# Two pairs of products run together at the head of token blocks 1 and 2

## The edit

In the up stages (sub-layers 0 and 2) the first two pairs of block 1 (6 and 7) and of block 2 (12 and 13) go through `up_joint`: the chunk is the outer loop, and for each chunk four matmuls are issued, `a` and `b` of both pairs, into four banks. The waits for all four banks stand ahead of the first matmul. In the q and k stage the first q and the first k product of blocks 1 and 2 run in the same manner, two matmuls for each chunk into two banks. The matmuls are the same ones; only their order and the place of the waits differ. Block 0 is unchanged.

```diff
+            def a_bank_free(s, q):
+                if q >= 3:
+                    e.wait_ge(AC.sem, AC["silu", s, q - 3])
+                elif s == 2:
+                    e.wait_ge(AC.sem, AC["yc", 1, 21 + q])
+
+            def b_bank_free(s, q):
+                if q >= 3:
+                    e.wait_ge(DV.sem, DV["h", s, q - 3])
+                elif s == 2:
+                    e.wait_ge(AC.sem, AC["ln", "post", 1, q])
+
+            def up_mm(w, q, half, k):
+                j, mm_, b = pairs[q]
+                col = 256 * half + 128 * mm_
+                return e.matmul(bank(3 * half + q % 3, NB[b]), lhsT=w[:, k, col:col + 128], rhs=uB[b][:, k, :],
+                                start=(k == 0), stop=(k == 7))
+
+            def u_ready(s, b, k):
+                if b == 0 and k % 2 == 1:
+                    e.wait_ge(DV.sem, DV["u", s, 0, k])
+                else:
+                    e.wait_ge(AC.sem, AC["u", s, b, k])
+
+            def up_joint(s, kind, q):
+                j, _, b = pairs[q]
+                w = piece_view(kind, j, 8)
+                for h in range(2):
+                    a_bank_free(s, q + h)
+                    b_bank_free(s, q + h)
+                for k in range(8):
+                    u_ready(s, b, k)
+                    for h in range(2):
+                        for half in range(2):
+                            mm = up_mm(w, q + h, half, k)
+                            if k == 7:
+                                mm.then_inc(MM.sem, MM("up", s, q + h, "ab"[half]))
+
             def up(s, kind):
                 for q, (j, mm_, b) in enumerate(pairs):
                     if mm_ == 0 and b == 0:
                         need_piece(kind, j)
                     w = piece_view(kind, j, 8)
-                    first = q == first_pair[b]
-                    if q >= 3:
-                        e.wait_ge(AC.sem, AC["silu", s, q - 3])
-                    elif s == 2:
-                        e.wait_ge(AC.sem, AC["yc", 1, 21 + q])
+                    if q in (first_pair[1], first_pair[2]):
+                        up_joint(s, kind, q)
+                        continue
+                    if q - 1 in (first_pair[1], first_pair[2]):
+                        if mm_ == 1 and b == 2:
+                            MM.name("piece", kind, j)
+                        continue
+                    a_bank_free(s, q)
                     for k in range(8):
-                        if first:
-                            if b == 0 and k % 2 == 1:
-                                e.wait_ge(DV.sem, DV["u", s, 0, k])
-                            else:
-                                e.wait_ge(AC.sem, AC["u", s, b, k])
-                        mm = e.matmul(bank(q % 3, NB[b]), lhsT=w[:, k, 128 * mm_:128 * mm_ + 128], rhs=uB[b][:, k, :],
-                                      start=(k == 0), stop=(k == 7))
+                        if q == 0:
+                            u_ready(s, b, k)
+                        mm = up_mm(w, q, 0, k)
                     mm.then_inc(MM.sem, MM("up", s, q, "a"))
                     if q == 9:
                         pre(s, 2, 4, 8)
-                    if q >= 3:
-                        e.wait_ge(DV.sem, DV["h", s, q - 3])
-                    elif s == 2:
-                        e.wait_ge(AC.sem, AC["ln", "post", 1, q])
+                    b_bank_free(s, q)
                     for k in range(8):
-                        mm = e.matmul(bank(3 + q % 3, NB[b]), lhsT=w[:, k, 256 + 128 * mm_:256 + 128 * mm_ + 128],
-                                      rhs=uB[b][:, k, :], start=(k == 0), stop=(k == 7))
+                        mm = up_mm(w, q, 1, k)
                     mm.then_inc(MM.sem, MM("up", s, q, "b"))
                     if mm_ == 1 and b == 2:
                         MM.name("piece", kind, j)
@@ -579,23 +612,36 @@
                     if coss[g] is not None:
                         e.wait_ge(DV.sem, DV["cos", coss[g]])
 
+                def unit_mm(idx, g, k):
+                    b, h, w = units[idx]
+                    wt = piece_view(("wq", "wk")[w], 0, 8)
+                    return e.matmul(bank(g % 3, NB[b]), lhsT=wt[:, k, 128 * h:128 * h + 128], rhs=uB[b][:, k, :],
+                                    start=(k == 0), stop=(k == 7))
+
                 for b in range(3):
                     for h in range(4):
                         for w in range(2):
                             idx = 8 * b + 2 * h + w
-                            kind = ("wq", "wk")[w]
                             if b == 0 and h == 0:
-                                need_piece(kind, 0)
-                            wt = piece_view(kind, 0, 8)
-                            bank_free(g)
-                            for k in range(8):
-                                if h == 0 and w == 0:
+                                need_piece(("wq", "wk")[w], 0)
+                            if b == 0 or h > 0:
+                                bank_free(g)
+                                for k in range(8):
+                                    if h == 0 and w == 0:
+                                        e.wait_ge(AC.sem, AC["u", 1, b, k])
+                                    mm = unit_mm(idx, g, k)
+                                mm.then_inc(MM.sem, MM("qk", idx))
+                            elif w == 0:
+                                bank_free(g)
+                                bank_free(g + 1)
+                                for k in range(8):
                                     e.wait_ge(AC.sem, AC["u", 1, b, k])
-                                mm = e.matmul(bank(g % 3, NB[b]), lhsT=wt[:, k, 128 * h:128 * h + 128], rhs=uB[b][:, k, :],
-                                              start=(k == 0), stop=(k == 7))
-                            mm.then_inc(MM.sem, MM("qk", idx))
+                                    for i in range(2):
+                                        mm = unit_mm(idx + i, g + i, k)
+                                        if k == 7:
+                                            mm.then_inc(MM.sem, MM("qk", idx + i))
                             if b == 2 and h == 3:
-                                MM.name("piece", kind, 0)
+                                MM.name("piece", ("wq", "wk")[w], 0)
                             evacs.append((AC, ("qkf", idx)))
                             coss.append(idx if b < 2 else None)
                             g += 1
```

## The computation

```python
def swiglu(u, w_up, w_down):
    a, b = jnp.split(u @ w_up, 2, axis=-1)
    return (jax.nn.silu(a) * b) @ w_down
...
    u = rmsnorm(x, ln_pre[0]) * (1.0 + sc) + sh                    # sub-layer 0
    x = x + 0.5 * gt * rmsnorm(swiglu(u, f1u, f1d), ln_post[0])
...
    u = rmsnorm(x, ln_pre[1]) * (1.0 + sc) + sh                    # sub-layer 1
    mix_out, k, v = mixer(u, w_in, ...)      # starts with q, k, v = u @ w_in
...
    u = rmsnorm(x, ln_pre[2]) * (1.0 + sc) + sh                    # sub-layer 2
    x = x + 0.5 * gt * rmsnorm(swiglu(u, f2u, f2d), ln_post[2])
```

## Baseline

| | |
|---|---|
| timed runs | 954.49, 1065.65, 1087.65 us |
| profiled execution, its own time | not listed apart; the timed run next to it is 954.49 us |
| its span, slowest core (all cores) | 948.7 us (938.6 to 948.7) |
| TensorE matmul busy | 860.2 us, 91% |
| ScalarE, VectorE busy | 427.0 us (45%), 351.4 us (37%) |
| `a` products (L471), idle before them | 213.1 us busy, 14.6 us idle |
| `b` products (L481), idle before them | 214.1 us busy, 0.5 us idle |
| TensorE waits for `u` of ScalarE at L471, at L594 (q and k) | 5.3 us in 9 waits, 4.0 us in 4 |

### One profiled run, no edit

One profiled execution on the slowest core, in us unless ns is written; L12 is line 12 of the kernel. 1 busy time (PEld: TensorE's weight loads), 2 busy tenths in 40 slices (PEclk: granted clock), 3 DMA queues, 4 the chain that ended last, 5 costly groups with the idle time before them and its releaser, 6 DMA issues.

```text
span 948.7 us, 16039 instructions; the slowest of 8 cores (938.6 to 948.7 us)
## 1 busy us (share of the span) xinstructions
PE 860.2 (91%) x5677; PEld 474.6 (50%) x5766; DVE 351.4 (37%) x613; ACT 427.0 (45%) x734; POOL 64.4 (7%) x95
## 2 busy tenths in 40 slices
PE   2199999999999998899999997988999999999994
PEld 0144656555544474455555565443465555554464
DVE  1123312122113456725756573457522212111247
ACT  3155311111124567776888885786531111112332
POOL 2200001000000022320000000000000000000001
PEclk9999999999999999999999997999899999999998
DMA  8992586985920169238020209221066613440013
GB/s 181 169 235 55 86 131 102 153 134 83 139 44 1 45 102 176 102 93 153 2 45 1 46 13 164 48 54 37 1 108 115 108 27 61 93 91 1 23 67 134
DMA packets 19853, 81.15 MB, mean 86 GB/s; under 512 B 4160, under 2 KB 6592, under 8 KB 12992
## 3 DMA queue, kind: packets, MB, share of 16 engines
q0 software_dynamic: 12512, 68.23, 42.7%
q1 hardware_dynamic: 6864, 11.50, 3.4%
q10 hardware_dynamic: 400, 0.39, 0.1%
HBM read 132.60 MB, written 10.49 MB: 151 GB/s over the span
## 4 chain that ended last, share of the span: by engine, by line
PE 77%; ACT 8%; DMA 6%; issue 4%; DVE 4%; POOL 0%; ACTq 0%; DVEq 0%; POOLq 0%
PE ps L521 22%; PE ps L471 18%; PE ps L481 18%; PE ps L700 5%; DMA ring<-up 4%; PE ps L669 3%; PE ps L684 3%; DVE SC L1113 2%; PE ps L594 2%; ACT R L804 2%; DMA ring<-wv 2%; ACT R L998 2%; PE ps L429 1%; PE ps L615 1%; PE ps L440 1%
## 5 line engine op out<-in xcount | busy, mean ns | idle before, releaser
L521 PE MATMUL ps<-R,ring 128*128 128x512 bf16 (+1 forms) x1230 | 228.9, 343 | 1.0
L471 PE MATMUL ps<-R,ring 128*128 128x512 bf16 (+1 forms) x1026 | 213.1, 346 | 14.6 <-DMA ring<-up 7.0
L481 PE MATMUL ps<-R,ring 128*128 128x512 bf16 (+1 forms) x1046 | 214.1, 347 | 0.5
L813 ACT ACTIVATE SC<-ps 128x512 f32<-128x512 f32 (+1 forms) x132 | 69.3, 525 | 269.9 <-PE ps L471 260.2
L1120 DVE TENSOR_TENSOR R<-ps,SC 128x512 bf16<-128x512 f32 (+1 forms) x132 | 79.5, 603 | 283.5 <-PE ps L481 254.8
L521 PEld LDWEIGHTS ps<-R,ring 128*128 128x128 bf16 x1248 | 121.6, 98 | 103.3 <-issue 0.2
L471 PEld LDWEIGHTS ps<-R,ring 128*128 128x128 bf16 x1056 | 103.2, 98 | 103.9 <-issue 20.7
L481 PEld LDWEIGHTS ps<-R,ring 128*128 128x128 bf16 x1056 | 103.9, 99 | 88.5 <-issue 3.7
L841 ACT ACTIVATE SC<-ps 128x512 bf16<-128x512 f32 (+1 forms) x72 | 37.7, 523 | 130.6 <-PE ps L521 123.4
L700 PE MATMUL ps<-R 128*128 128x129 bf16 x800 | 67.7, 224 | 10.3 <-ACT R L998 3.6
L998 ACT ACTIVATE R<-ps,small 128x1024 bf16<-128x1024 f32 x64 | 69.2, 1112 | 14.8 <-PE ps L684 13.4
(11 more groups left out here) (126 smaller groups left out, 558.3 us busy)
## 6 DMA issues: line engine op xcount, KB each, us to landing
ring<-up POOLq DMA_DIRECT2D x22, 1024.0 KB, 15.8
ring<-wmod POOLq DMA_DIRECT2D x18, 1024.0 KB, 14.9
ring<-dn POOLq DMA_DIRECT2D x8, 1408.0 KB, 11.4
yT<-xTs SPq DMA_DIRECT2D x17, 256.0 KB, 2.1
xTs<-xT POOLq DMA_DIRECT2D x4, 1024.0 KB, 21.6
ring<-wc POOLq DMA_DIRECT2D x4, 768.0 KB, 19.1
vout<-R SPq DMA_DIRECT2D x10, 256.0 KB, 5.3
kT<-R SPq DMA_DIRECT2D x8, 256.0 KB, 3.6
```

The costliest lines, as they stand in the source:

```text
L471: mm = e.matmul(bank(q % 3, NB[b]), lhsT=w[:, k, 128 * mm_:128 * mm_ + 128], rhs=uB[b][:, k, :], start=(k == 0), stop=(k == 7))
L481: mm = e.matmul(bank(3 + q % 3, NB[b]), lhsT=w[:, k, 256 + 128 * mm_:256 + 128 * mm_ + 128], rhs=uB[b][:, k, :], start=(k == 0), stop=(k = ...
L521: mm = e.matmul(bank(g % 3, n), lhsT=w[:, k, col:col + 128], rhs=rhs[b][:, k, :], start=(k == 0), stop=(k == nk - 1))
L813: e.activation(out=sil[:, q % 2, 0:NB[b]], in_=bank(q % 3, NB[b]), func=AF.Silu).then_inc(AC.sem, AC("silu", s, q))
```

## A guess before measuring

The prediction took TensorE as the bound (91% of the span) where the change acts. Its losses of 1.0 + 0.8 + 2.0 + 0.3, about 4 us on the 954.5 us run, gave 958 us, range 949 to 966.

## Measured

The kernel now needs 0.87% more time.

The kernel with the joint pairs took 961.2 to 962.3 us, against 951.8 and 954.5 us of the kernel before: a ratio of 1.0087, 95% interval 1.0068 to 1.0105, or 8.3 us slower. Runs in which one die had a granted clock near 0.82 (1099 us) are left out of it.

A forecast was written before the change was run, and what follows sets the result against it.

The forecast's parts named there:

- the wait moves ahead: Head of block 1, first up stage: joint start waits for pair 4's product until 76.45 us; wait moved, not removed.
- block 2: Head of block 2: wait for the product ending at 99.84 us; 1.2 us lost less 0.2, each up stage, 2.0 together.
- the heads of block 1: Start of block 1 in the first and last up stage: losses of 1.0 and 0.8 us.
- the stretch at half clock: After the pause: 3.6 us at 0.58 expected again, about 1.6 us more; last up stage 4.7 us at 0.50.
- q and k: q and k products: 2.8 us pause shrinks, q's evacuation no longer covered by k; loss nil to 0.5, 0.3 in sum.
- The rival: Dense matmuls after the single pause keep full clock, giving back some 1.6 + 2.4 us and more; kernel ends at 951 us.

## Looking back

### Why the prediction had the wait right and the size too small

**The main cause.** The joint pairs ask for four banks ahead of their first matmul, and the fourth is freed by the product of pair 4, which stands in VectorE's program behind all eight normalised chunks of block 1. On the slowest core TensorE stood still 4.84 and 5.05 us at the two heads of block 1 (its first products in each up stage), in place of 2.1 and 2.7 us of shorter waits before, and more time at half clock followed. Two tests show it, both with the q and k products as before. In a variant that keeps chunk outside but runs pair by pair, moving the second pair's waits behind the first pair took the kernel from 1.0063 to 0.9937 of before, 12.0 us. With the joint pairs kept and only the products of pairs 4 and 10 moved ahead of the last two chunks, the time fell from 1.0098 to 1.0004. With the half clock behind it the wait makes 5.8 us of the 8.4 that the up stages lost (4.2 in the two heads, 1.6 at block 2); the other 2.6 are the late squares below. The Trainium skill, page "PSUM — Partial Sum Buffer", section "Engine vs sequencer instructions", says that VectorE's and ScalarE's queues are strictly first in, first out; this agrees with the product at 76.81 us starting behind the chunks started at 75.49.

**Right: the wait moves ahead.** It was forecast that the joint pairs would start at 76.45 us, on the release of that bank. They started at 77.74, in a trace whose product of pair 4 comes 1.04 us later for other reasons: 76.70 on the old scale, 0.25 us behind the product's end.

**Right: block 2.** The first pair of block 2 was forecast to wait for the product of pair 10, at a loss of 1.0 us in each up stage. The step from the product of pair 11 to that of pair 14 grew from 4.25 to 5.03 and 5.05 us, 0.8 each.

**Too small: the heads of block 1, and the clock in them.** The forecast took over the stretch at half clock from the kernel before at its old length, and came to losses of 1.0 and 0.8 us. Measured were 2.17 and 2.05, together 4.2 in place of 1.8. At equal clock a head went from 9.98 to 11.3 us, so the wait makes 1.3 us a head, 2.6 in all, and the other 1.6 us is added half clock, for which the forecast had nothing. The mean stretches at half clock grew from 2.56 and 3.41 us a core, 5.97 in the two heads, to 4.69 and 5.12, 9.81 in all. Filling the pause with 22 matmuls without use kept the granted clock at 1.0 and took the head of stage three from 13.47 to 11.32 us: it gave back the clock, not the wait. The Trainium skill, page "TensorE: Matmul & The Clock Gate", section "What's actually happening", calls half rate the state that activity releases; the trace agrees, with 0.50 behind the pause of 4.84 us and 1.00 where the pause was filled.

**Missed: the third stage's squares.** The forecast had no term for what comes after the joint pairs, and this is the largest single miss. In stage three VectorE updates x of block 2 behind the product of pair 6. The joint order ends all four banks together, so that this product came 8.3 us behind that of pair 5 in place of 3.6; ScalarE squared the new x late, and TensorE waited for the squares at three places, 0.59, 0.34 and 0.60 us, with a step 2.6 us longer in all. In stage one block 2's x needs no such update, and that step stayed at 2.49. The pair by pair order with all bank waits first, where pair 6 is done 16 matmuls sooner, had 2.49 in both, and took 1.0063 against 1.0098.

**Too small: q and k.** 0.3 us was forecast, for a shorter pause and a new wait for the copy of q. Both came: 2.17 us in place of 2.82, and 0.78 us behind, and at full clock the stretch was some 0.3 us longer than on cores 4 to 7 before. Yet with the joint q and k products alone the kernel took 1.0015 of before, 1.4 us (interval 0 to 2.9). All eight cores of that trace had half clock behind the pause, and none of the trace before; since other kernels with the old products had it there too, the cause of the other 1.1 us stays open.

**The sum.** 1.0 + 0.8 + 2.0 + 0.3, about 4 us, was forecast; the steps measured give 2.2 + 2.05 + 2.6 + 1.6 in the up stages and about 1.4 in q and k, 9.8, and the timed ratio 8.3 (6.5 to 10). The steps of the forecast that failed are thus the squares put at nothing, 2.6 us short, and the heads of block 1, 2.4 us short, 1.6 of it because the half clock was kept at its old length. The rival, that dense matmuls behind one pause keep the clock up, went the other way round: half clock was in every one of the sixteen heads after, against ten before.

### What to carry to other kernels

Before several accumulations are run side by side to hide a wait for their input, find for each bank the instruction that frees it, and read where that stands in its engine's program: if it comes behind the very work that makes the input, the wait only moves ahead. Put the wait for each bank at the first matmul that writes it, or move the release forward. Here the first took the pair by pair order from a loss of 6 us to a gain of 6, and the second took the joint order from a loss of 9 us to none. And look behind the reordered stretch for work that hung on the first result that used to come early.

### What the hardware showed that had not been expected

The same waits did not bring the same clock on all cores. In the kernel before, with waits of 0.3 to 2.0 us between single matmuls, the stretches at half clock in a head were from none to 6.8 us, 2.56 and 3.41 us a core in the mean. With one pause of 3.6 to 5.1 us every head had some, 4.69 and 5.12 us in the mean; with one pause of 2.2 to 3.1 us it was 1.71 and 2.56; with pauses of 0.7 to 1.7 us, most of them followed by one of 0.4, none. So it was the longer pause that was dearer, and cutting a wait into pieces with lone matmuls is not shown to help. And 22 useless matmuls in each of two pauses made the kernel 8.6 us faster, part of it outside the place where they ran.
